# Modulation products with the weights as the stationary side: scale, shift and gate by channel instead of by row

## The chip, the cores and the metric

The kernel runs on one NeuronCore of a Trainium2 chip. The metric is the time of one execution on the device in microseconds (us), taken as the median of several runs. Engines are named as in the profile: PE is TensorE's matmul side, PEld its loads of the stationary operand, DVE is VectorE, ACT is ScalarE, POOL is GpSimd, and SPq is the sequencer of SyncE, which issues most of the transfers.

## The reference, cut to what matters

One layer of a hybrid backbone runs over 128 context tokens and 1024 latent tokens, with 1024 channels. Each of the two groups has one modulation vector (`c_ctx` for context, `c` for latents), and everything the change touches comes out of these few lines:

```python
ada = jax.nn.silu(mod) @ p['ada_w'] + p['ada_b']      # (1024) @ (1024, 3072)
shift, scale, gate = jnp.split(ada, 3, -1)            # 1024 values each
h = rms_norm(x, p['g_pre']) * (1.0 + scale) + shift
z = h @ p['w_in']                                     # (tokens, 1024) @ (1024, 4096)
...                                                   # three mixers on z, concatenated to `out`
x = x + gate * rms_norm(out, p['g_post'])
```

All data is float32. `ada_w` is 12 MB, `w_in` 16 MB.

## The kernel before, in words

Channels stand on the 128 partitions and tokens on the free axis, as `hT[channel in tile, tile k of 8, token]`. The normalised input is made by transposing `x` on TensorE and applying scale and shift per partition on the way out of PSUM, so scale and shift are needed by channel: `scl` and `shf` are tiles of 128 partitions by (8 channel tiles, 2 groups).

**Start.** SyncE loads small vectors as rows of `va` (list `VEC_ROWS`), and the first 2048 columns of `ada_w` as eight pieces of 1 MB into a ring of three slots; a piece is loaded once the piece three before it was used (`s_wu`). TensorE takes the silu of the two modulation vectors, `smod`, as the stationary side (128 partitions by 2 columns) and streams 512 columns of the piece against it: four products per piece, 32 in all (L541). A float32 product is executed in two passes, and the trace lists each pass. The result stands in PSUM as two rows (one for each group) of 2048 values. VectorE adds `ada_b` (L672), loaded for this into both rows, TensorE transposes the two rows piece by piece (16 transposes, L549) into 128 partitions by 32 values, and VectorE makes `shf` (L675) and `scl` (L676), which release `s_sc`. [...] On TensorE, two transposes of the vectors (L545, L546) stand between the products and L549; on VectorE, the copies of the vectors (L661 to L669) stand ahead of L672.

**Input.** TensorE transposes `x` (L558, 24 PSUM banks); the first four banks don't wait for `s_sc`. ScalarE writes the rounded input from each bank (L465, waits for `s_sc`), VectorE writes the full one (L683), and VectorE or POOL takes the difference (L687, L421).

**Projection.** 32 tiles of 128 output channels are computed, each of three column blocks times eight channel tiles times three products (L609, L610, L611), from rounded and rest parts of weights and input; tile `j` and tile `j+1` use PSUM banks 0 to 2 and 3 to 5. Two tiles share one 1 MB piece of `w_in`.

**Gate.** The last 1024 columns of `ada_w` are four more pieces in the same ring. After tiles 3, 5, 7 and 9 TensorE works off one of them: `smod` is stationary again, two rows of 1024 values accumulate in banks 6 and 7 (L626, four products or eight passes for each piece). At tile 10 VectorE adds `ada_b` and multiplies by `g_post` on two rows (L773, L774), SyncE stores the two rows contiguously in DRAM (L349), and at the end of the kernel they are read back, spread over all partitions. The source tile of this store lies where the short convolution writes, so VectorE waits for the store (`s_gst`) before the first convolution of tile 12 (L731).

**Rest.** The mixers follow (chunked scan from about 556 us) and the output projection.

Of the kernel before, what the change touches and what calls it, by code (L numbers as in the profile page):

```python
# [25 lines left out]
ALU = mybir.AluOpType  # L26
# [4 lines left out]
P = 128  # L31
# [20 lines left out]
_n = 0  # L52
for _name, _rows in (("c_ctx", 8), ("c", 8), ("g_pre", 8), ("conv_b_bias", 2), ("ln_b_g", 2), ("ln_b_b", 2),
                     ("mu", 14), ("w0", 8), ("a0", 8), ("k_k", 4), ("k_a", 4), ("r_k", 4), ("gn_g", 4),
                     ("gn_b", 4), ("conv_a", 6)):
    VEC_ROWS[_name] = (_n, _rows)
    _n += _rows
N_VEC = _n
# [33 lines left out]
def hybrid_step_kernel(nc, x_prompt, x_sample, c, state_rwkv, c_ctx, ada_w, ada_b, g_pre, g_post, w_in,  # L92
# [3 lines left out]
    with ctx:  # L96
# [43 lines left out]
        omu = sb("omu", 14)  # L140
        shf = sb("shf", KT, 2)
        scl = sb("scl", KT, 2)
        small = sb("small", 36)
        epst = sb("epst", 4)
        lvl = sb("lvl", LEVELS, C)
# [57 lines left out]
        xa, ya = rT, zc[:, 16:18, :]  # L203
        va, vb = raw[:, 0, 0:P], raw[:, 0, P:2 * P]
        junk = kn[:, 16:16 + D_MODEL]
        spare = rT.rearrange("p a w -> p (a w)")
        row, adab = spare[0:2, 0:2048], spare[0:2, 2048:4096]
        grow, gpost = zc[0:2, 16, 0:D_MODEL], zc[0:2, 17, 0:D_MODEL]
        blocks = raw[:, 1, 0:7 * P].rearrange("p (l j) -> p l j", l=7)
        triw = nsum[:, 0:4 * P].rearrange("p (l j) -> p l j", l=4)  # L210
        ss, rs = small[:, 0:9], small[:, 9:18]
# [9 lines left out]
        s_vec = sem1("vectors_landed")  # L221
        s_w2 = sem1("lora_landed")
        s_x = [sem1(f"x_landed_{i}") for i in range(3)]
        s_adab = sem1("ada_b_landed")
        s_wl = [sem1(f"weights_landed_{i}") for i in range(RING)]
        s_wu = sem1("weights_used")
        s_wh = sem1("weights_rounded")
# [1 line left out]
        s_hf = sem1("hT_copied_full")  # L229
        s_hs = [sem1("hT_rest_by_pool"), sem1("hT_rest_by_dve")]  # L230
        s_gu = sem1("gate_weights_used")
        s_gr = sem1("gate_row_ready")
        s_gst = sem1("gate_row_stored")
        s_const = sem1("constants_built")
        s_pool = sem1("pool_chain")
        s_dve = sem1("dve_chain")
# [3 lines left out]
        s_vc = sem1("vectors_copied")  # L240
        s_tm = sem1("tanh_of_modulation")
        s_smod = sem1("silu_of_modulation")
        s_row = sem1("ada_rows_copied")
        s_at = sem1("ada_transposed")
        s_sc = sem1("scale_shift_ready")
        s_ss = sem1("squares_summed")
        s_ms = sem1("mean_square_ready")
# [53 lines left out]
        with nc.Block() as block:  # L301
            @block.sync
            def _(sp):
                def flat(a):
                    names = "abcd"[:len(a.shape)]
                    return a if len(names) == 1 else a.rearrange(f"{' '.join(names)} -> ({' '.join(names)})")

                def load_ada(k):
                    sp.dma_start(ring[:, k % RING, :], ada_w[0, k * P:(k + 1) * P, 0:2048]).then_inc(s_wl[k % RING], 16)

                given = {"c_ctx": c_ctx, "c": c, "g_pre": g_pre, "conv_b_bias": conv_b_bias, "ln_b_g": ln_b_g,
                         "ln_b_b": ln_b_b, "mu": mu, "w0": w0, "a0": a0, "k_k": k_k, "k_a": k_a, "r_k": r_k,
                         "gn_g": gn_g, "gn_b": gn_b, "conv_a": conv_a}
                for name, (r0, n) in VEC_ROWS.items():
                    sp.dma_start(va[r0:r0 + n, :], flat(given[name]).rearrange("(r p) -> r p", p=P)).then_inc(
                        s_c if name in ("c_ctx", "c") else s_vec, 16)
                    if name == "c":
                        for k in range(RING):
                            load_ada(k)
                sp.dma_start(vb[0:N_CB, :], conv_b.rearrange("a j (h p) -> (a j h) p", p=P)).then_inc(s_vec, 16)  # L320

                def spill(first, tiles, ready, count, spilled):
                    sp.wait_ge(ready, count)
                    sp.dma_start(mix_dram[first:first + 2].rearrange("m p w -> p m w"), tiles).then_inc(spilled, 16)

                for n, (kind, k) in enumerate(LOADS):
                    if n >= RING:
                        before, m = LOADS[n - RING]
                        used, per = {"ada": (s_wu, 1), "gate": (s_gu, 1), "z": (s_z, 2)}[before]
                        sp.wait_ge(used, per * (m + 1))  # L330
                    slot = ring[:, n % RING, :]
                    if kind == "ada":
                        if k >= RING:
                            load_ada(k)
                    elif kind == "gate":
                        sp.dma_start(slot.rearrange("p (k n) -> p k n", k=2),
                                     ada_w[0, 2 * k * P:2 * (k + 1) * P, 2048:3072].rearrange("(k p) n -> p k n", p=P)).then_inc(s_wl[n % RING], 16)
                    else:
                        at = 256 * PIECES[k][1]
                        sp.dma_start(slot.rearrange("p (k n) -> p k n", k=KT),  # L340
                                     w_in[0, :, at:at + 256].rearrange("(k p) n -> p k n", p=P)).then_inc(s_wl[n % RING], 16)
                    if n == 0:
                        for s in range(2):
                            sp.dma_start(adab[s:s + 1, :], ada_b[:, 0:2048]).then_inc(s_adab, 16)
                            sp.dma_start(grow[s:s + 1, :], ada_b[:, 2048:3072]).then_inc(s_adab, 16)
                            sp.dma_start(gpost[s:s + 1, :], g_post).then_inc(s_adab, 16)
                    if (kind, k) == ("z", GATE_AFTER + GATES + 2):
                        sp.wait_ge(s_gr, 1)
                        sp.dma_start(gate_dram, grow).then_inc(s_gst, 16)  # L349
                    if (kind, k) == ("z", 4):  # L350
                        spill(4, T[:, 4:6, :], s_gc, 2, s_sg)
                    if (kind, k) == ("z", 5):
                        spill(6, T[:, 6:8, :], s_gc, 4, s_sg)
                    if (kind, k) == ("z", MIX0 // 2 + RING):
                        spill(0, ya, s_ya, 2, s_sa)
                    if (kind, k) == ("z", MIX0 // 2 + RING + 1):
                        spill(2, T[:, 6:8, :], s_yb, 2, s_sb)
                sp.wait_ge(s_gst, 16)
                sp.wait_ge(s_sg, 32)
                sp.wait_ge(s_sa, 16)  # L360
                sp.wait_ge(s_sb, 16)
# [170 lines left out]
            def _(pe):  # L532
# [4 lines left out]
                mods = smod[:, :].rearrange("p (s k) -> p k s", k=KT)  # L537
                for k in range(KT):
                    pe.wait_ge(s_wl[k % RING], 16 * (k // RING + 1))
                    for b in range(4):  # L540
                        last = pe.matmul(ps[0:2, b, :], mods[:, k, :], ring[:, k % RING, 512 * b:512 * b + 512],  # L541
                                         start=(k == 0), stop=(k == KT - 1))
                    last.then_inc(s_wu, 1)
                pe.wait_ge(s_vec, 16 * (len(VEC_ROWS) - 1))
                pe.transpose(ps[:, 6, 0:N_VEC], va[0:N_VEC, :], eye[0:N_VEC, 0:N_VEC]).then_inc(s_vt, 1)  # L545
                pe.transpose(ps[:, 7, 0:N_CB], vb[0:N_CB, :], eye[0:N_CB, 0:N_CB]).then_inc(s_vt, 1)  # L546
                pe.wait_ge(s_row, 1)
                for m in range(16):
                    last = pe.transpose(ps[:, 4, 2 * m:2 * m + 2], row[:, P * m:P * m + P], eye[0:2, 0:2])  # L549
                last.then_inc(s_at, 1)  # L550
                pe.wait_ge(s_xn, 9)
                for n, (k, at, w, i0, _) in enumerate(HT_BANKS):
                    if n == 4:
# [38 lines left out]
                for j in range(len(TILES)):  # L592
# [27 lines left out]
                    if j % 2 and 0 <= g < GATES:  # L620
                        n = LOADS.index(("gate", g))
                        pe.wait_ge(s_wl[n % RING], 16 * (n // RING + 1))
                        for k in (2 * g, 2 * g + 1):
                            for b in range(2):
                                at = D_MODEL * (k % 2) + 512 * b
                                last = pe.matmul(ps[0:2, 6 + b, :], mods[:, k, :], ring[:, n % RING, at:at + 512],  # L626
                                                 start=(k == 0), stop=(k == KT - 1))
                        last.then_inc(s_gu, 1)
                pe.wait_ge(s_kr, 1)
                for a in range(PAIRS):  # L630
# [8 lines left out]
            def _(dve):  # L639
# [18 lines left out]
                for i in range(9):  # L658
# [9 lines left out]
                dve.tensor_scalar(oka[:, :], cols("k_a"), -0.5, 1.0, ALU.mult, ALU.add)  # L668
                dve.tensor_scalar(omu[:, :], cols("mu"), -1.0, 1.0, ALU.mult, ALU.add)  # L669
                dve.wait_ge(s_wu, KT)  # L670
                dve.wait_ge(s_adab, 96)
                dve.tensor_tensor(row, ps[0:2, 0:4, :].rearrange("p b n -> p (b n)"), adab, ALU.add).then_inc(s_row, 1)  # L672
                dve.wait_ge(s_at, 1)
                cols4 = ps[:, 4, 0:32].rearrange("p (m s) -> p m s", s=2)
                dve.tensor_copy(shf[:, :, :], cols4[:, 0:KT, :])  # L675
                dve.scalar_tensor_tensor(out=scl[:, :, :], in0=cols4[:, KT:, :], scalar=1.0,  # L676
                                         in1=cols("g_pre").unsqueeze(2).to_broadcast([P, KT, 2]),
                                         op0=ALU.add, op1=ALU.mult).then_inc(s_sc, 1)
                dve.wait_ge(s_sc, 1)
# [88 lines left out]
                for j, kind in enumerate(TILES):  # L768
                    h, z = j % 2, zbanks(j)
                    i = j - TILES.index(kind)  # L770
                    if j == 2 * (GATE_AFTER + GATES):
                        dve.wait_ge(s_gu, GATES)
                        link(dve.tensor_tensor(grow, ps[0:2, 6:8, :].rearrange("p b n -> p (b n)"), grow, ALU.add))  # L773
                        dve.tensor_tensor(grow, grow, gpost, ALU.mult).then_inc(s_gr, 1)  # L774
                    if kind in ("u1", "gb", "cg", "bg", "ga", "gc"):
                        dve.wait_ge(s_z, j + 1)
                    if kind == "u1":
# [7 lines left out]
                    elif kind == "cg":  # L785
                        dve.wait_ge(s_xa, h + 1)
                        dve.tensor_tensor(as3(xa[:, h, :]), as3(xa[:, h, :]), z, ALU.mult).then_inc(s_cx, 1)
                        dve.wait_ge(s_cx, h + 1)
                        dve.wait_ge(s_gst, 16)
                        conv_a_half(h)  # L790
                    elif kind == "bg":
                        dve.tensor_tensor(as3(ya[:, h, :]), as3(ya[:, h, :]), z, ALU.mult).then_inc(s_bg, 1)
# [1017 lines left out]
```

## Time and profile before

| | |
|---|---|
| Median of three runs | 1237.46 us (1235.92 to 1238.48) |
| Time of the profiled execution | 1235.28 us |
| Its span in the profile | 1233.6 us |
| PE / PEld busy | 91% / 82% of the span |
| DVE / ACT / POOL busy | 55% / 32% / 30% |
| Granted TensorE clock, mean | 0.965 of full |

[...]

### The profile page before, as it was taken

The numbers are of one execution on the slowest core, as the hardware profiler recorded it, in microseconds if no ns is written. First come the engines' busy times: TensorE is split into PE (matmuls) and PEld (weight loads), VectorE is DVE, ScalarE is ACT, GpSimd is POOL, SyncE is SP. The second block draws the span as 40 slices with busy tenths as digits, with TensorE's granted clock in tenths as the row PEclk, the third lists the DMA queues.
The fourth block names the chain that finished last, engine by engine and source line by source line (L and its number), as shares of the span: only waits on it lengthen the run. The fifth ranks groups of instructions, "written<-read, shape, count | busy, mean of one in ns | idle before, by whom it ended". The sixth has DMA issues, their size and how long they took to land. (4 is left out here: it accounts for less than half of the span.)

```text
span 1233.6 us, 36488 instructions
## 1 busy us (share of the span) xinstructions
PE 1126.9 (91%) x16691; PEld 1009.9 (82%) x16691; DVE 683.0 (55%) x937; ACT 394.3 (32%) x706; POOL 373.8 (30%) x326
## 2 busy tenths in 40 slices
PE   4869998999889999995899999999999999869997
PEld 0369887899869988975899999999999999646686
DVE  0561004948746222255677777778787877374542
ACT  3331100101113233223354344444434443253321
POOL 6161111111303222313333334334534444041110
PEclk9979998999989999997899999999999999979999
DMA  9501233211102201000000000000000000180121
GB/s 375 174 1 35 69 108 107 69 35 44 60 1 73 79 29 35 1 1 10 3 4 13 4 3 4 4 4 3 4 4 4 4 3 4 63 315 35 69 103 52
DMA packets 29974, 61.76 MB, mean 50 GB/s; under 512 B 3296, under 2 KB 21364, under 8 KB 28666
## 3 DMA queue, kind: packets, MB, share of 16 engines
q1 hardware_dynamic: 28332, 54.17, 12.7%
q10 hardware_dynamic: 1488, 5.24, 1.1%
q8 instruction: 132, 2.16, 0.7%
q14 instruction: 22, 0.18, 0.1%
HBM read 49.68 MB, written 9.73 MB: 48 GB/s over the span
## 5 line engine op out<-in xcount | busy, mean ns | idle before, releaser
L609 PE MATMUL ps<-input_rounded,weights_rounded 128*128 128x386 f32 x768 | 266.3, 347 | 10.2 <-DVE zc L779 5.2
L611 PE MATMUL ps<-input_rounded,weights_rest 128*128 128x386 f32 x768 | 262.2, 341 | 0.0
L610 PE MATMUL ps<-input_rest,weights_rounded 128*128 128x386 f32 x768 | 262.2, 341 | 0.0
L1261 POOL TENSOR_TENSOR arena<-arena,lvl 128x512 f32<-128x512 f32 x108 | 136.3, 1275 | 206.9 <-DVE arena L1340 105.9
L609 PEld LDWEIGHTS ps<-input_rounded,weights_rounded 128*128 128x128 f32 x768 | 147.0, 191 | 18.4 <-issue 12.6
L610 PEld LDWEIGHTS ps<-input_rest,weights_rounded 128*128 128x128 f32 x768 | 146.8, 191 | 0.9 <-issue 0.6
L611 PEld LDWEIGHTS ps<-input_rounded,weights_rest 128*128 128x128 f32 x768 | 146.9, 191 | 0.0
L412 POOL TENSOR_TENSOR weights_rest<-arena,weights_rounded 128x2048 fp32r<-128x2048 f32 x16 | 75.6, 4722 | 209.8 <-ACT weights_rounded L458 209.8
L1014 PE MATMUL ps<-arena 64*64 64x64 f32 x2880 | 103.2, 221 | 17.6 <-DVE arena L1358 16.4
L1014 PEld LDWEIGHTS ps<-arena 64*64 64x64 f32 x2880 | 94.0, 137 | 20.7 <-DVE arena L1358 20.7
L1006 PE MATMUL ps<-arena 64*64 64x64 f32 x2880 | 104.1, 221 | 6.2 <-issue 3.4
L1006 PEld LDWEIGHTS ps<-arena 64*64 64x64 f32 x2880 | 95.0, 136 | 11.8 <-issue 7.7
L804 DVE SCALAR_TENSOR_TENSOR zc<-arena,hmu,zc 128x1156 f32<-128x1156 f32 x14 | 41.4, 2958 | 107.1 <-POOL arena L432 107.1
L1191 ACT ACTIVATE arena<-ps 128x512 f32<-128x512 f32 x90 | 52.8, 587 | 122.2 <-DVE arena L1362 114.5
L1362 DVE STREAM_TRANSPOSE arena<-ps 128x512 f32<-128x512 f32 x72 | 51.4, 714 | 65.7 <-PE ps L1014 65.7
L970 PE MATMUL ps<-arena 64*64 64x128 f32 x1152 | 72.7, 276 | 8.1 <-DVE arena L1334 8.1
L1358 DVE TENSOR_TENSOR arena<-eyes,ps 128x512 f32<-128x512 f32 x90 | 61.5, 683 | 31.4 <-PE ps L1006 31.4
L432 POOL TENSOR_TENSOR arena<-arena 128x1156 f32<-128x1156 f32 x14 | 30.3, 2163 | 155.5 <-ACT arena L518 152.8
L721 DVE SCALAR_TENSOR_TENSOR zc<-zc,cb 128x113 f32<-128x113 f32 (+14 forms) x120 | 73.0, 650 | 1.8
L970 PEld LDWEIGHTS ps<-arena 64*64 64x64 f32 x1152 | 66.0, 138 | 8.4 <-DVE arena L1334 8.3
L458 ACT ACTIVATE weights_rounded<-arena 128x2048 fp32r<-128x2048 f32 x16 | 30.6, 1915 | 98.8 <-DMA arena<-in_w_in 52.9
L1340 DVE TENSOR_TENSOR arena<-ps,tri 128x512 f32<-128x512 f32 x72 | 49.4, 686 | 11.9 <-PE ps L970 9.2
(227 smaller groups left out, 1958.4 us busy)
## 6 DMA issues: line engine op xcount, KB each, us to landing
arena<-in_w_in SPq DMA_DIRECT2D x16, 1024.0 KB, 5.4
arena<-in_ada_w SPq DMA_DIRECT2D x12, 1024.0 KB, 6.8
mix_scratch<-zc SPq DMA_DIRECT2D x4, 1158.0 KB, 9.2
out<-arena SPq DMA_DIRECT2D x9, 512.0 KB, 2.6
zc<-in_x_sample ACTq DMA_DIRECT2D x2, 2048.0 KB, 20.5
zc<-in_w_out SPq DMA_DIRECT2D x4, 1024.0 KB, 8.4
arena<-in_x_sample SPq DMA_DIRECT2D x8, 512.0 KB, 3.3
zc<-mix_scratch SPq DMA_DIRECT2D x1, 2316.0 KB, 18.2
```

The source lines that it names most:

```text
L412: pool.tensor_tensor(w_rest[:, LOADS.index(("z", p)) % RING, :], slot, w_round[:, p % 2, :].bitcast(F32), ALU.subtract).then_inc(s_wo1, 1)
L609: pe.matmul(o, w_hi[:, k, cut], hi_of_h[:, k, cols_b], start=(k == 0), stop=False)
L610: pe.matmul(o, w_hi[:, k, cut], lo_of_h[k][:, cols_b], start=False, stop=False)
L611: last = pe.matmul(o, w_lo[:, k, cut], hi_of_h[:, k, cols_b], start=False, stop=(k == KT - 1))
L721: done = dve.scalar_tensor_tensor(out=o[:, a:b], in0=x[:, a + off * step:b + off * step], scalar=w, in1=o[:, a:b], op0=ALU.mult, op1=ALU.add)
L970: last = pe.matmul(ps[r, 4 + 2 * slot + d, P * a:P * a + P], BK[r, d, a, slot, :], QK[n % 2][r, d, a, :, :], start=True, stop=True)
L1006: last = pe.matmul(bank(0)[r, d, a, :], U[r, d, a, :], X[r, d, a, :], start=True, stop=True)
L1014: last = pe.matmul(bank(1)[r, d, a, :], PX[r, d, a, :], Y[r, d, a, :], start=True, stop=True)
L1191: act.activation(Y if l < LEVELS - 1 else YF, bank(1), ACT.Copy).then_inc(q_Y, 1)
L1261: pool.tensor_tensor(flat(Um[l % 3]), TA[n % 2][:, :, :, 0, :].rearrange("p d a c -> p (d a) c"), lvl[:, l, :].unsqueeze(1).to_broadcast([ ...
L1358: dve.tensor_tensor(flat(PX), eye8(), flat(bank(0)), ALU.subtract).then_inc(q_F, 1)
L1362: dve.transpose(flat(X), flat(bank(1))).then_inc(q_X, 1)
```

## The change

The two operands of the modulation's products swap their parts. A block of 128 by 128 weights becomes the stationary side and the two columns of `smod` stream against it, so that the 128 output channels of the block come out on the partitions. A piece takes 16 products instead of four at the start, and the gate 16 (8 for each channel tile) instead of four for each piece. The two rows, their transposes and the row-wise additions go away; `ada_b` and `g_post` are loaded as further rows of `va`, come out by channel with the other vectors, and are added or multiplied on 128 partitions. The gate stands by channel in `gcol`, and two stores write it to DRAM element by element. `gcol` has memory of its own; the wait of tile 12 is kept, for both stores.

```diff
-                     ("gn_b", 4), ("conv_a", 6)):
+                     ("gn_b", 4), ("conv_a", 6), ("ada_b", 24), ("g_post", 8)):
...
-                    if n == 0:
-                        for s in range(2):
-                            sp.dma_start(adab[s:s + 1, :], ada_b[:, 0:2048]).then_inc(s_adab, 16)
-                            sp.dma_start(grow[s:s + 1, :], ada_b[:, 2048:3072]).then_inc(s_adab, 16)
-                            sp.dma_start(gpost[s:s + 1, :], g_post).then_inc(s_adab, 16)
                     if (kind, k) == ("z", GATE_AFTER + GATES + 2):
                         sp.wait_ge(s_gr, 1)
-                        sp.dma_start(gate_dram, grow).then_inc(s_gst, 16)
+                        for s in range(2):
+                            sp.dma_start(gate_dram[s].rearrange("(m p) -> p m", p=P), gcol[:, :, s],
+                                         allow_slow_non_contiguous=True).then_inc(s_gst, 16)
...
                 for k in range(KT):
                     pe.wait_ge(s_wl[k % RING], 16 * (k // RING + 1))
-                    for b in range(4):
-                        last = pe.matmul(ps[0:2, b, :], mods[:, k, :], ring[:, k % RING, 512 * b:512 * b + 512],
-                                         start=(k == 0), stop=(k == KT - 1))
+                    for m in range(2 * KT):
+                        last = pe.matmul(ps[:, 4, 2 * m:2 * m + 2], ring[:, k % RING, P * m:P * m + P], mods[:, k, :],
+                                         start=(k == 0 and m == 0), stop=(k == KT - 1), skip_group_check=True)
                     last.then_inc(s_wu, 1)
...
-                pe.wait_ge(s_row, 1)
-                for m in range(16):
-                    last = pe.transpose(ps[:, 4, 2 * m:2 * m + 2], row[:, P * m:P * m + P], eye[0:2, 0:2])
-                last.then_inc(s_at, 1)
...
                         for k in (2 * g, 2 * g + 1):
-                            for b in range(2):
-                                at = D_MODEL * (k % 2) + 512 * b
-                                last = pe.matmul(ps[0:2, 6 + b, :], mods[:, k, :], ring[:, n % RING, at:at + 512],
-                                                 start=(k == 0), stop=(k == KT - 1))
+                            for m in range(KT):
+                                at = D_MODEL * (k % 2) + P * m
+                                last = pe.matmul(ps[:, 6, 2 * m:2 * m + 2], ring[:, n % RING, at:at + P], mods[:, k, :],
+                                                 start=(k == 0 and m == 0), stop=(k == KT - 1), skip_group_check=True)
                         last.then_inc(s_gu, 1)
...
                 dve.wait_ge(s_wu, KT)
-                dve.wait_ge(s_adab, 96)
-                dve.tensor_tensor(row, ps[0:2, 0:4, :].rearrange("p b n -> p (b n)"), adab, ALU.add).then_inc(s_row, 1)
-                dve.wait_ge(s_at, 1)
-                cols4 = ps[:, 4, 0:32].rearrange("p (m s) -> p m s", s=2)
-                dve.tensor_copy(shf[:, :, :], cols4[:, 0:KT, :])
-                dve.scalar_tensor_tensor(out=scl[:, :, :], in0=cols4[:, KT:, :], scalar=1.0,
+                ada_bias = cols("ada_b").unsqueeze(2).to_broadcast([P, 3 * KT, 2])
+                link(dve.tensor_tensor(modc[:, :, :], ps[:, 4, 0:4 * KT].rearrange("p (m s) -> p m s", s=2),
+                                       ada_bias[:, 0:2 * KT, :], ALU.add))
+                dve.tensor_copy(shf[:, :, :], modc[:, 0:KT, :])
+                dve.scalar_tensor_tensor(out=scl[:, :, :], in0=modc[:, KT:, :], scalar=1.0,
                                          in1=cols("g_pre").unsqueeze(2).to_broadcast([P, KT, 2]),
                                          op0=ALU.add, op1=ALU.mult).then_inc(s_sc, 1)
...
                         dve.wait_ge(s_gu, GATES)
-                        link(dve.tensor_tensor(grow, ps[0:2, 6:8, :].rearrange("p b n -> p (b n)"), grow, ALU.add))
-                        dve.tensor_tensor(grow, grow, gpost, ALU.mult).then_inc(s_gr, 1)
+                        link(dve.tensor_tensor(gcol[:, :, :], ps[:, 6, 0:2 * KT].rearrange("p (m s) -> p m s", s=2),
+                                               ada_bias[:, 2 * KT:, :], ALU.add))
+                        dve.tensor_tensor(gcol[:, :, :], gcol[:, :, :],
+                                          cols("g_post").unsqueeze(2).to_broadcast([P, KT, 2]), ALU.mult).then_inc(s_gr, 1)
...
-                        dve.wait_ge(s_gst, 16)
+                        dve.wait_ge(s_gst, 32)
```

## Rows read from the trace of the kernel before

**Rows 1.** The page: busy time and share of each engine over the span.

```profile
PE 1126.9 (91%) x16691; PEld 1009.9 (82%) x16691; DVE 683.0 (55%) x937; ACT 394.3 (32%) x706; POOL 373.8 (30%) x326
```

**Rows 2.** Timeline of PE, 0 to 70 us: start, duration, count, idle before and releaser.

```profile
10.22 12.78 PE L541 MATMUL ps<-arena,smod 128*2 128x512 f32 x24 [5.02 <-DMA arena<-in_ada_w]
28.65 18.97 PE L541 MATMUL ps<-arena,smod 128*2 128x512 f32 x40 [5.65 <-DMA arena<-in_ada_w]
47.56 0.30 PE L545 MATMUL ps<-eye,arena 86*128 86x86 f32 x1
50.92 1.15 PE L549 MATMUL ps<-eye,zc 2*128 2x2 f32 x16 [2.87 <-DVE zc L672]
```

**Rows 3.** Timeline of DVE and ACT around the end of the modulation's products.

```profile
48.60 2.27 DVE L672 TENSOR_TENSOR zc<-ps,zc 2x2048 f32<-2x2048 f32 x1
52.11 0.17 DVE L675 COPY shf<-ps 128x16 f32<-128x16 f32 x1 [1.24 <-PE ps L549]
52.20 0.16 DVE L676 SCALAR_TENSOR_TENSOR scl<-ps,vec 128x16 f32<-128x16 f32 x1
...
52.43 0.80 ACT L465 ACTIVATE input_rounded<-ps,shf,scl 128x128 fp32r<-128x128 f32 x2 [18.59 <-DVE scl L676]
```

**Rows 4.** Timeline of SyncE's queue: the later pieces of the first load.

```profile
16.17 21.52 SPq L309 DMA_DIRECT2D arena<-in_ada_w  x5
```

**Rows 5.** Loads of the stationary side by shape: count, then busy time, mean ns.

```profile
L961 PEld LDWEIGHTS ps<-arena,a2s 128*128 128x128 f32 x144 | 18.1, 198 | 0.0
```

**Rows 6.** Timeline of PEld around two groups of float32 products with 128x128 weights.

```profile
581.49 0.97 PEld L961 LDWEIGHTS ps<-arena,w2s 128*128 128x128 f32 x8
582.37 0.97 PEld L961 LDWEIGHTS ps<-arena,a2s 128*128 128x128 f32 x8
...
558.13 1.78 PEld L961 LDWEIGHTS ps<-arena,w2s 128*128 128x128 f32 x8 [5.78 <-POOL arena L1249]
559.79 1.58 PEld L961 LDWEIGHTS ps<-arena,a2s 128*128 128x128 f32 x8
```

**Rows 7.** Stretches: length, busy PE PEld DVE ACT POOL (records), granted clock, DMA share, GB/s.

```profile
25.00:32.00 7.00, 3.35 (x4) 0.47 (x5) 0.00 (x0) 4.29 (x7) 0.00 (x0) 0.51 0.84 347
32.00:48.00 16.00, 16.00 (x39) 3.26 (x37) 6.55 (x12) 1.80 (x4) 0.00 (x0) 1.00 0.76 244
48.00:52.40 4.40, 1.53 (x21) 1.46 (x20) 3.12 (x10) 0.00 (x0) 0.00 (x0) 1.00 0.89 315
52.40:55.80 3.40, 3.40 (x18) 3.10 (x17) 2.74 (x9) 3.37 (x9) 1.21 (x3) 0.51 0.00 0
...
79.00:82.40 3.40, 0.00 (x0) 0.00 (x0) 3.31 (x4) 0.00 (x0) 2.05 (x3) 1.00 0.00 0
...
83.20:86.80 3.60, 3.60 (x14) 3.60 (x13) 0.00 (x0) 0.00 (x0) 3.55 (x1) 0.53 0.00 0
...
558.00:561.00 3.00, 2.84 (x13) 2.87 (x14) 0.68 (x1) 0.53 (x3) 0.00 (x0) 0.50 0.29 66
580.00:584.00 4.00, 3.59 (x66) 3.40 (x68) 2.18 (x4) 0.87 (x3) 0.98 (x1) 1.00 0.00 0
```

**Rows 8.** Timeline of PE at the last piece of the gate.

```profile
225.98 3.60 PE L626 MATMUL ps<-arena,smod 128*2 128x512 f32 x8
229.50 0.45 PE L609 MATMUL ps<-input_rounded,weights_rounded 128*128 128x386 f32 x1
```

**Rows 9.** Timeline of DVE and of SyncE's queue from tile 10 to tile 12.

```profile
240.54 1.21 DVE L773 TENSOR_TENSOR zc<-ps,zc 2x1024 f32<-2x1024 f32 x1
...
269.31 0.82 DVE L731 TENSOR_SCALAR zc<-zc,cah 128x1158 f32<-128x1158 f32 x1
...
243.03 0.26 SPq L349 DMA_DIRECT2D gate_scratch<-zc  x1
```

**Rows 10.** The longest wait of PE, 86 to 540 us: total, times, longest.

```profile
PE ps L569 <- DVE zc L721: 5.9, 1, 5.9
```

**Rows 11.** The page, transfer queues: packets, MB, share of 16 engines' span.

```profile
q1 hardware_dynamic: 28332, 54.17, 12.7%
```

More of the change, by code:

```diff
@@ L142, in hybrid_step_kernel @@
         scl = sb("scl", KT, 2)
+        modc = sb("modc", 2 * KT, 2)
+        gcol = sb("gcol", KT, 2)
         small = sb("small", 36)
@@ L205, in hybrid_step_kernel @@
         junk = kn[:, 16:16 + D_MODEL]
-        spare = rT.rearrange("p a w -> p (a w)")
-        row, adab = spare[0:2, 0:2048], spare[0:2, 2048:4096]
-        grow, gpost = zc[0:2, 16, 0:D_MODEL], zc[0:2, 17, 0:D_MODEL]
         blocks = raw[:, 1, 0:7 * P].rearrange("p (l j) -> p l j", l=7)
@@ L223, in hybrid_step_kernel @@
         s_x = [sem1(f"x_landed_{i}") for i in range(3)]
-        s_adab = sem1("ada_b_landed")
         s_wl = [sem1(f"weights_landed_{i}") for i in range(RING)]
@@ L231, in hybrid_step_kernel @@
         s_gu = sem1("gate_weights_used")
-        s_gr = sem1("gate_row_ready")
-        s_gst = sem1("gate_row_stored")
+        s_gr = sem1("gate_columns_ready")
+        s_gst = sem1("gate_stored")
         s_const = sem1("constants_built")
@@ L242, in hybrid_step_kernel @@
         s_smod = sem1("silu_of_modulation")
-        s_row = sem1("ada_rows_copied")
-        s_at = sem1("ada_transposed")
         s_sc = sem1("scale_shift_ready")
@@ L312, in _ @@
                          "ln_b_b": ln_b_b, "mu": mu, "w0": w0, "a0": a0, "k_k": k_k, "k_a": k_a, "r_k": r_k,
-                         "gn_g": gn_g, "gn_b": gn_b, "conv_a": conv_a}
+                         "gn_g": gn_g, "gn_b": gn_b, "conv_a": conv_a, "ada_b": ada_b, "g_post": g_post}
                 for name, (r0, n) in VEC_ROWS.items():
@@ L357, in _ @@
                         spill(2, T[:, 6:8, :], s_yb, 2, s_sb)
-                sp.wait_ge(s_gst, 16)
+                sp.wait_ge(s_gst, 32)
                 sp.wait_ge(s_sg, 32)
```

## The prediction

> **What bounds the kernel now.** I read the page first. PE is busy 91% of the span and no other engine over 55% [rows 1]; that is an average, so the next question is where the changed work lies. The timeline of PE gives the places. The start is a chain: products of the modulation from 10.22 us, a pause for the fourth piece until 28.65, products until 47.56, then the two vector transposes, the addition on VectorE, 16 transposes, and the projection's input from about 52 [rows 2, 3]. Until `scl` is ready nothing of the input can leave PSUM: ScalarE waited 18.59 us for it and went on at 52.43 [rows 3]. From 86 to 540 us PE waits 5.9 us at most at a time [rows 10], so a delay of the start, or of PE in the gate's pieces, comes out at the end almost one for one. The reader should see that neither place is a matter of VectorE's or the transfers' share: what counts is when `s_sc` comes, and how long PE stays away from the tiles four times.
>
> **The start, PE's side.** Before: 64 passes of 512 columns. After: 8 pieces of 16 products of 2 passes, 256 passes, each with a load of 128 columns and a stream of 2. The stream is nearly nothing; what a pass costs is the load. The nearest rows are L961, float32 with 128x128 weights: from the first load of one group of eight to the first of the next is 582.37 - 581.49 = 0.88 us, 0.110 us a pass, where the granted clock is 1.00, and 559.79 - 558.13 = 1.66 us, 0.21 us a pass, where it is 0.50 [rows 6, 7]. These passes also stream 128 columns, and the streams lie beside the loads; mine can't be dearer for their stream. From above a load that overlaps with nothing would cost its whole listed duration, 0.198 us [rows 5], which I hold unlikely since eight of them are started in 0.88 us. So a piece costs 32 x 0.110 = 3.5 us at full clock and 32 x 0.21 = 6.7 us at half. Before, a piece at full clock was eight passes, 3.52 us for the gate's (225.98 to 229.50) [rows 8]. The swap gains nothing on PE: four times the passes at a quarter of the price. All now turns on the clock.
>
> **The clock.** The old passes of 512 columns got it back: it was at half from about 25 to 32 us, after the pause that began near 23, and was at full speed from 32 to 48 [rows 2, 7]. (The kernel's first passes ran at half speed too: 24 took 12.78 us where 24 x 0.43 are 10.3 [rows 2], which is six passes of 0.86 us, until about 15 us.) After the products it fell: in 48 to 52.4 PE had 3 us of idleness and then the 16 transposes L549, each a load of 128 columns and a stream of 2, and it was at half from 52.4 to 55.8, where it came back under transposes with 128-column streams [rows 2, 7]. L549 is the only work in this trace of the shape that the change brings (256 passes at the start and 128 at the gate, against 16), and the clock fell 0.4 us behind it; but the idleness before it may have done that alone. So no row settles whether a long stretch of loads with hardly any stream is granted the full clock. I take it that it isn't, because the one sample points that way.
>
> **The start, summed.** At half clock throughout: 256 x 0.21 = 53.8 us from 10.2, so the last load starts at 64.0 and its result is there about 64.3. The transfers don't hold this up: the fourth piece landed by 28.65 although it was issued at 16.17 [rows 2, 4], and would now be wanted at 10.2 + 3 x 6.7 = 30.4. Against 47.56 that is 16.7 us later. Behind it the change saves: from L545's start the copies of the vectors took 1.04 us until L672 began at 48.60 [rows 2, 3]; they stay. L672 (2.27), its way to PE, L549 (1.15) and the way back took until 52.11, 3.5 us; in their place stands one addition on 128 partitions by 32 values, by L675 some 0.17 us and 0.05 until the next [rows 3]. Net 3.3 us saved. The start comes 16.7 - 3.3 = 13.4 us later. The larger set of vector rows (118 instead of 86) and two small loads for six lie under the first pieces' transfer, since the next piece is only issued at 16.17, when the first is used [rows 4].
>
> **The gate.** Each piece is again 32 passes, 3.5 us at full clock, as before: nothing by itself. But if loads don't hold the clock, it may fall in or behind each piece. What that costs has a row: PE stood still for 3.4 us and more until 82.4, as long as a gate piece, and from 83.2 to 86.8 the clock was 0.53 [rows 7]. A stretch of 3.4 us at half speed loses 1.7 us of work. Four times 1.7 is 6.8 us. From below nothing (the clock stays up through the piece); from above the rest of a piece runs at half too, 3.5 us each, 14 us. I take 6.8. VectorE's part shrinks (L773 and L774, 1.2 us each on two rows, become two of 0.2), with no one waiting: at nothing.
>
> **The gate's store.** Two stores of 1024 values, 4 bytes each, replace one of two 4 KB rows. It goes out after 240.54 and is wanted at 269.31 [rows 9]: 27 us of cover. The page gives 12.7% of 16 engines over 1233.6 us for 28332 packets, 0.088 us each of one engine [rows 11]; 2048 of them on 16 engines are 11 us. Hidden, at nothing, unless the small writes cost more than twice that. SyncE's next load of weights is only due at tile 12's end, and has the ring's depth ahead of it. [...]
>
> **Sum.** 13.4 + 6.8 = 20.2 us. The profiled execution took 1235.28 us and would take 1255.5; the median of the runs shown lies 2.2 us above it, so I forecast 1257.7, say 1258.
>
> **The rivals.**
>
> *The clock stays full under loads (the other side).* The mechanism is at the start: PE is occupied without a gap from 10.2 to 48 as before. Priced by the rows: half speed until about 15 us (22 passes), the rest of three pieces (74 x 0.110 = 8.1) until 23.1; the pause; half from 28.65 to 32 (16 passes), then 144 x 0.110 = 15.8, so the last load ends about 47.9 and the products end 0.3 us later than before. The 3.3 us saved remain: 3.0 us gained, gate nothing, 1234.5. For it: transposes with 128-column streams, at half speed with loads between, brought the clock up by 55.8 [rows 7]. Against it: the fall right behind L549. It decides if the clock in 32 to 48 us reads 1.00. [...]
>
> *The start loses, the gate doesn't.* Clock at half in the start's long stretch, but at full through the gate's short ones. 13.4 us alone: 1251. It is the lower part of my case.
>
> *The store is late.* If element writes cost four times the mean packet, 45 us, VectorE would begin the convolution of tile 12 some 18 us late. It is idle only part of that time, and PE is held up once a tile's reader is over a tile (12.7 us) late: 5 us and more on top of either case. Against it: the 11 us above.
>
> *Loads overlap nothing.* 256 x 0.198 = 51 us even at full clock, as slow as my case by another road; at half twice that, 1290 and over. Against it: rows 6.
>
> **How the numbers follow.** Half clock at the start, with what it takes at the gate: 0.63, own range 1250 to 1268 (gate 0 to 14 us, and 2 us for where the clock's later falls come to lie, about the spread of the three runs). Full clock: 0.27, 1232 to 1237. The store late 0.04, loads that overlap nothing 0.03, the rest 0.03 (a clock that comes and goes, between the two). Both signs hold much of the chance, so the range must reach over both: 1232 to 1268. A measurement of this kernel can tell 0.2%, 2.5 us. The full-clock case at 3.0 us gained falls on both sides of that bound: 0.17 faster, 0.10 no difference. All others are slower: 0.73.
>
> **What the changed profile would show.** The granted clock in 32 to 48 us: 0.50 for my case. The distance of L541's loads: 0.21 us (0.11 for the rival, 0.2 at clock 1.00 if they don't overlap). The last of them: about 64 us, or 48. From L545 to `scl`: 1.5 us instead of 4.8. The four gate pieces: 3.5 us each and the clock behind them 0.5 for some 3.4 us. The store's landing before 269 plus the delay of the start. I am wrong if the full clock is granted to loads, or if a pass of 2 columns costs something that L961 hides in its 128-column stream.

## The result: 1.5% slower, by the clock

| | before | after |
|---|---|---|
| Median, us | 1237.97 (1235.92 to 1240.09, 4 runs) | 1257.09 (1255.27 to 1258.66, 4 runs) |
| Profiled execution / its span, us | 1235.28 / 1233.6 | 1255.27 / 1253.5 |
| Ratio to before | | 1.0154, 95% interval 1.0129 to 1.0178 |

The forecast was 1258. The profile after, first the page. To compare with [rows 1, 11]:

```profile
PE 1155.7 (92%) x16963; PEld 1076.5 (86%) x16963; DVE 680.1 (54%) x937; ACT 394.5 (31%) x706; POOL 372.8 (30%) x326
...
q1 hardware_dynamic: 30448, 54.16, 12.6%
```

The page hardly shows what happened: PE's share of the span is one point higher, and the mean granted clock, a share of full speed, is 0.965 in both. The timeline of PE shows the start (the line numbers have moved: L534 stands for L541, L538 for L545, L547 for L558, L598 for L609, L615 for L626):

```profile
10.17 54.75 PE L534 MATMUL ps<-smod,arena 128*128 128x2 f32 x256 [5.02 <-DMA arena<-in_ada_w]
64.78 0.44 PE L538 MATMUL ps<-eye,arena 118*128 118x118 f32 x1
...
87.03 0.66 PE L598 MATMUL ps<-input_rounded,weights_rounded 128*128 128x386 f32 x1 [0.80 <-POOL input_rest L414]
```

and that of VectorE its end, which answers to [rows 3]:

```profile
66.05 0.18 DVE L661 TENSOR_TENSOR modc<-ps,vec 128x32 f32<-128x32 f32 x1
66.26 0.17 DVE L663 COPY shf<-modc 128x16 f32<-128x16 f32 x1
66.35 0.17 DVE L664 SCALAR_TENSOR_TENSOR scl<-modc,vec 128x16 f32<-128x16 f32 x1
```

The pause for the fourth piece is gone [rows 2], because the products are now slower than the transfers: 256 passes stand (64.50 - 10.14) / 255 = 0.213 us apart, from the start of the first load to that of the last. `scl` starts at 66.35 instead of 52.20, 14.15 us later, and the first product of tile 0 comes 14.1 us later than before (there at 72.91).

Why a pass costs 0.213 us there is seen beside the same passes at the gate. Loads of the stationary side, by shape, 0 to 260 us (count, then busy time, mean ns):

```profile
L534 PEld LDWEIGHTS ps<-smod,arena 128*128 128x128 f32 x256 | 54.7, 333 | 5.1 <-issue 5.1
...
L615 PEld LDWEIGHTS ps<-smod,arena 128*128 128x128 f32 x128 | 15.0, 192 | 0.0
```

One instruction with one shape has a mean of 333 ns at the start and 192 ns at the gate; 0.33 and 0.19 us are also what L961's loads take at the two levels of the clock [rows 5, 6]. The gate pieces themselves took as long as before. Timeline of PEld at the first one:

```profile
144.57 3.72 PEld L615 LDWEIGHTS ps<-smod,arena 128*128 128x128 f32 x32
148.20 0.19 PEld L598 LDWEIGHTS ps<-input_rounded,weights_rounded 128*128 128x128 f32 x1
...
149.22 0.33 PEld L598 LDWEIGHTS ps<-input_rounded,weights_rounded 128*128 128x128 f32 x1
149.54 0.33 PEld L599 LDWEIGHTS ps<-input_rest,weights_rounded 128*128 128x128 f32 x1
```

32 passes in 3.63 us, 0.113 each. (From start to start: the group is listed for 3.72 us, as the records of loads in a row overlap, here the last with the next by 0.09.) A microsecond behind them the loads of the tile turn from 0.19 to 0.33 us: the clock fell. By stretches, with the columns of [rows 7]:

```profile
10.00:65.00 55.00, 54.83 (x257) 54.80 (x257) 6.44 (x11) 10.68 (x18) 10.34 (x40) 1.00 0.64 233
...
149.20:152.60 3.40, 3.40 (x12) 3.40 (x12) 0.00 (x0) 0.00 (x0) 0.00 (x0) 0.50 0.90 283
180.00:183.40 3.40, 3.40 (x13) 3.40 (x12) 0.00 (x0) 0.00 (x0) 0.00 (x0) 0.51 0.78 198
210.60:214.00 3.40, 3.40 (x13) 3.40 (x12) 0.00 (x0) 0.00 (x0) 0.00 (x0) 0.50 0.90 204
...
244.80:248.20 3.40, 3.40 (x12) 3.40 (x12) 3.33 (x5) 1.39 (x1) 0.00 (x0) 0.50 0.93 293
```

Behind each of the four pieces (144.74, 175.22, 205.69 and 241.36 us, 3.6 us each; the last fall begins at that piece's very end) stand 3.4 us at half clock, with 12 or 13 products listed, where 3.4 us at 1.00 have 21 (152.8 to 156.2 us). The first row is the trap of this trace: the granted clock reads 1.00 from 10 to 65 us, while every duration in it is that of half. The column prints 1.00 up to the first fall that it shows, in this execution at 80.9 us. The way back to full speed, which must lie ahead of that fall, can be seen only in the work: 11 loads of L547 are listed from 68 to 70 us and 17 from 70 to 72. The mean of 0.965 counts the 55 us as full, too. In experiment e9 the first fall shown lies at 18.4 us, ahead of nearly all the passes, which makes their level readable; its time is much the same as after's (1256.33 us), and its mean clock reads 0.941.

The delay, read off the starts of the same work in both traces: `scl` 14.15 us, tile 0 14.1, the gate pieces 14.05, 15.45, 16.8 and 15.4, the layer norm's first product 16.8 (341.4 to 358.2), the scan's first 16.7 (558.1 to 574.8), the scan's last group of L961 19.0 (1017.1 to 1036.1), the span 19.9.

### The profile page after: what moved, and what is told of

Same layout as the page of the kernel before. It is cut to its first block and busy times, and to the rows that moved or that the text cites. A ratio compares the mean times of both kernels' runs of the same rounds, so it can differ in the third digit from the quotient of the medians.

```text
span 1253.5 us, 37028 instructions
## 1 busy us (share of the span) xinstructions
PE 1155.7 (92%) x16963; PEld 1076.5 (86%) x16963; DVE 680.1 (54%) x937; ACT 394.5 (31%) x706; POOL 372.8 (30%) x326
## 5 line engine op out<-in xcount | busy, mean ns | idle before, releaser
L598 PE MATMUL ps<-input_rounded,weights_rounded 128*128 128x386 f32 x768 | 269.0, 350 | 7.5 <-DVE zc L769 3.4
L600 PE MATMUL ps<-input_rounded,weights_rest 128*128 128x386 f32 x768 | 265.1, 345 | 0.0
L599 PE MATMUL ps<-input_rest,weights_rounded 128*128 128x386 f32 x768 | 264.9, 345 | 0.0
L598 PEld LDWEIGHTS ps<-input_rounded,weights_rounded 128*128 128x128 f32 x768 | 149.3, 194 | 12.1 <-issue 8.1
L1004 PE MATMUL ps<-arena 64*64 64x64 f32 x2880 | 103.8, 221 | 18.9 <-DVE arena L1348 16.8
L534 PE MATMUL ps<-smod,arena 128*128 128x2 f32 x256 | 54.7, 353 | 5.0 <-DMA arena<-in_ada_w 5.0
```

What stands on the lines that cost most here:

```text
L534: last = pe.matmul(ps[:, 4, 2 * m:2 * m + 2], ring[:, k % RING, P * m:P * m + P], mods[:, k, :], start=(k == 0 and m == 0), stop=(k == KT ...
L598: pe.matmul(o, w_hi[:, k, cut], hi_of_h[:, k, cols_b], start=(k == 0), stop=False)
L599: pe.matmul(o, w_hi[:, k, cut], lo_of_h[k][:, cols_b], start=False, stop=False)
L600: last = pe.matmul(o, w_lo[:, k, cut], hi_of_h[:, k, cols_b], start=False, stop=(k == KT - 1))
L1004: last = pe.matmul(bank(1)[r, d, a, :], PX[r, d, a, :], Y[r, d, a, :], start=True, stop=True)
```

## The experiments

Eleven kernels; the kernel before ran in rounds beside them, at a median of 1237.27, 1238.04 and 1237.63 us in the three groups e1 to e4, e5 to e8 and e9 to e11. Theory K: a stretch of loads with 2-column streams is not granted the full clock. Rival O: 0.213 us is the price of such a pass at any clock. Rival S: only the start matters. The line of the stretched product differs between the kernels, but it always names `smod`.

**e1, the start alone, and e2, the gate alone.** e1 gives the gate back its old form:

```diff
-                            for m in range(KT):
-                                at = D_MODEL * (k % 2) + P * m
-                                last = pe.matmul(ps[:, 6, 2 * m:2 * m + 2], ring[:, n % RING, at:at + P], mods[:, k, :],
+                            for b in range(2):
+                                at = D_MODEL * (k % 2) + 512 * b
+                                last = pe.matmul(ps[0:2, 6 + b, :], mods[:, k, :], ring[:, n % RING, at:at + 512],
...
-                        for s in range(2):
-                            sp.dma_start(gate_dram[s].rearrange("(m p) -> p m", p=P), gcol[:, :, s],
+                        sp.dma_start(gate_dram, grow).then_inc(s_gst, 16)
```

> Only the start has the new products; the gate is as before (rows, 512-column streams, one row-wise store). Theory K (a stretch of 128-column loads with 2-column streams is not granted the full clock): the start's passes stand 0.213 us apart, scale is ready 14.1 us later than before, the clock does not fall behind the four gate pieces, and the time is that of before plus 14, about 1252. Rival S (the falls behind the gate pieces cost nothing, since other falls of before go away for them, and all of the loss is the start's): the time is that of the whole change, 1257. Rival O (0.213 us is what such a pass costs at any clock): the start as in K, so it is not told apart here.

Measured: 1251.82 us, ratio 1.0123 (1.0105 to 1.0142), 14.6 us more than before. The passes take 54.74 us as in the change, and no fall stands behind the gate pieces: 140 to 150, 170 to 182, 200 to 210 and 238 to 246 us are at 1.00.

e2 gives the start its old form (`row`, `adab`, L549 and their semaphores back) and keeps the new gate with its two stores:

```diff
-                    for m in range(2 * KT):
-                        last = pe.matmul(ps[:, 4, 2 * m:2 * m + 2], ring[:, k % RING, P * m:P * m + P], mods[:, k, :],
+                    for b in range(4):
+                        last = pe.matmul(ps[0:2, b, :], mods[:, k, :], ring[:, k % RING, 512 * b:512 * b + 512],
```

> Only the gate has the new products and the two element-wise stores; the start is as before. Theory K: passes 0.110 us apart, a fall of the clock to half for 3.4 us behind each of the four pieces, together 6.8 us of work, less what before loses by a fall of its own near 210 us (up to 3): 1241 to 1245. Rival S: no difference from before, 1238.

Measured: 1242.89 us, ratio 1.0052 (1.0033 to 1.0071), 5.6 us more. The clock fell at 133.4, 164.1, 194.8 and 232.4 us, at the end of the first piece (129.92 to 133.59) and less than 1 us behind the others, for 3.4 us each. Rival S falls: the gate costs something of its own. The two parts add up within their intervals: 14.6 + 5.6 = 20.2 us, against 19.1 of the whole.

**e3, e4 and e5, longer streams behind the same loads.** The same blocks are loaded, in the same number of passes; the moving side is the two columns of `smod` repeated 64, 16 or 32 times, and only the first copy is read. With 128 columns the results need four banks, so the first transposes of the input wait for `s_sc` too.

```diff
-                        last = pe.matmul(ps[:, 4, 2 * m:2 * m + 2], ring[:, k % RING, P * m:P * m + P], mods[:, k, :],
-                                         start=(k == 0 and m == 0), stop=(k == KT - 1), skip_group_check=True)
+                        at = 128 * (m % 4)
+                        last = pe.matmul(ps[:, 0 + m // 4, at:at + 128], ring[:, k % RING, P * m:P * m + P],
+                                         mods[:, k, :].unsqueeze(1).to_broadcast([P, 64, 2]),
+                                         start=(k == 0 and m % 4 == 0), stop=(k == KT - 1), skip_group_check=True)
```

> The whole change with the same loads and the same number of passes, but every pass streams 128 columns instead of 2 (the two columns of smod 64 times over; the first copy is used). The first input transposes wait for scale too. Theory K, if the clock comes with longer streams: passes 0.11 us apart from 15 us on, no fall behind the gate pieces, scale ready about 3 us before that of before, 1235. Rival O: passes stay 0.21 us apart at the start or get dearer by the stream, 1257 or more. If the clock does not come with 128 columns either, the start costs as in the change, 1257.

Measured: 1235.72 us, ratio 0.9984 (0.9972 to 0.9996). The timeline of PE for e3:

```profile
10.02 12.33 PE L535 MATMUL ps<-smod,arena 128*128 128x128 f32 x96 [4.89 <-DMA arena<-in_ada_w]
27.87 20.76 PE L535 MATMUL ps<-smod,arena 128*128 128x128 f32 x160 [5.52 <-DMA arena<-in_ada_w]
48.47 0.27 PE L540 MATMUL ps<-eye,arena 118*128 118x118 f32 x1
```

and a stretch of it:

```profile
34.00:48.00 14.00, 14.00 (x127) 14.00 (x126) 6.26 (x10) 1.12 (x2) 0.00 (x0) 1.00 0.80 257
```

127 passes in 14 us are 0.110 us each, with 64 times as many columns streamed in each: the pass that does more is the cheaper one. No fall stands behind the gate pieces, of which the first begins at 128.70 us:

```profile
128.00:134.00 6.00, 6.00 (x47) 6.00 (x47) 1.36 (x1) 1.14 (x1) 0.00 (x0) 1.00 0.58 189
```

The stretches 157 to 166, 186 to 195 and 223 to 232 us, with the other three pieces, read 1.00 as well. All that the change lost is back. `scl` starts at 49.78, 2.4 us ahead of before: from the first vector transpose to `scl` it is now 1.3 us instead of 4.6, and the products end 0.9 us later (the transposes start at 48.47 instead of 47.56).

> As the one before with 32 columns in each pass. Theory K does not say which streams are enough: either the clock at the start is full from about 15 us (1235) or it stays at half (1257); the gate pieces may differ from the start in this. Rival O: 1257 whatever the columns.

Measured: 1256.44 us, ratio 1.0159 (1.0138 to 1.0180), in start and gate like the change itself: 256 passes in 54.80 us, and four falls behind the pieces (146.6 to 149.8, 177.3 to 180.5, 208.0 to 211.2 and 245.5 to 248.7 us read 0.50).

> The whole change with 64 columns streamed in each pass. 32 columns left the clock at half in the start (1256.4), 128 brought it to full (1235.7); nothing says which side 64 falls on. If the clock comes: 1235; if not: 1256.

Measured: 1251.19 us, ratio 1.0105 (1.0084 to 1.0127). The expectation took the answer for one of two, and it was a third: with 64 columns the start stays at half (256 passes in 54.85 us), while at the gate, where the clock is at full already, it is held; no fall stands behind the four pieces (144.5 to 152, 174 to 182, 204 to 212 and 241 to 250 us read 1.00). The time is that of e1 (1251.82). The two kernels share the start; e1 stores the gate as two rows, e5 element by element, so the new stores cost nothing that shows. e4, with the same start, the same stores and the four falls, took 1256.44: what the gate costs goes with the falls.

**e6, other work between the same passes.**

```diff
+                        if m % 4 == 3:
+                            pe.matmul(ps[:, 0, :], eye[:, :], eye[:, :].unsqueeze(1).to_broadcast([P, 4, P]),
+                                      start=True, stop=True)
```

> The whole change with its 2-column passes, plus one product of 512 columns on constants behind every fourth product of the start (32 in all, added work whose result is used by nothing). Theory K: the clock comes up at about 15 us although the useful passes are the same, and these stand 0.11 us apart; a piece then takes 3.5 + 4 x 0.86 = 7.0 us and the whole start about as long as in the change (65 us), with the clock at full behind it. Rival O (such a pass costs 0.21 at any clock): a piece takes 6.8 + 3.4 = 10.2 us and scale comes 25 us later than in the change.

Measured: 1310.92 us, ratio 1.0588 (1.0564 to 1.0613). My expectation was wrong: I had taken it from theory K that long streams in between would bring the clock, and it did not come. (The clock column reads 1.00 here too, from 10 to 120 us; it is the price of known work that tells the level.) Timeline of PE for e6, near the end of the products:

```profile
102.52 1.71 PE L534 MATMUL ps<-smod,arena 128*128 128x2 f32 x8
104.09 2.05 PE L537 MATMUL ps<-eye 128*128 128x512 f32 x2
105.93 1.71 PE L534 MATMUL ps<-smod,arena 128*128 128x2 f32 x8
```

From the first of two passes of 512 columns to the next 2-column one are 105.93 - 104.09 = 1.84 us; eight such passes took 3.52 us at full clock [rows 8], so two would be 0.88. It is the price at half, and each of the 64 loads of the added products is listed at 333 ns. The run doesn't separate K from O, since the clock was at half in it throughout.

**e9, the clock brought up ahead of the passes.**

```diff
+                for _ in range(7):
+                    pe.matmul(ps[:, 3, :], eye[:, :], eye[:, :].unsqueeze(1).to_broadcast([P, 4, P]),
+                              start=True, stop=True)
                 for k in range(KT):
```

> The whole change with its 2-column passes; seven products of 512 columns on constants stand ahead of the first piece, one after the other (added work, result used by nothing), so that the clock is at full when the useful passes begin, some 6 us later than in the change. Theory K: the first passes stand 0.11 us apart, within some microseconds the clock falls, with the fall on the record, and from there they stand 0.21 apart to the end; the time is 1257 to 1262. Rival O: 0.21 us from the first pass on, with a clock of 1.00 beside it. Third way: the clock stays at full to the end of the products, then the start is at most 3 us later than before, 1240.

Measured: 1256.33 us, ratio 1.0160 (1.0144 to 1.0175). The stretches of e9; the added products ended at about 15 us, and the record has a fall at 18.4 us:

```profile
15.00:17.00 2.00, 2.00 (x21) 2.00 (x19) 0.00 (x0) 0.72 (x1) 1.62 (x7) 1.00 1.01 403
...
19.00:72.00 53.00, 52.98 (x246) 51.97 (x247) 11.04 (x32) 12.10 (x23) 4.68 (x21) 0.50 0.55 192
```

and the loads within them, by the timeline of PEld:

```profile
15.77 1.31 PEld L537 LDWEIGHTS ps<-smod,arena 128*128 128x128 f32 x11
...
24.28 5.45 PEld L537 LDWEIGHTS ps<-smod,arena 128*128 128x128 f32 x25
```

From the first of eleven loads to the last are 1.31 - 0.19 = 1.12 us, 0.11 us a pass. After the fall the 25 loads give (5.45 - 0.33) / 24 = 0.213. The same instruction in the same loop, without a gap: rival O falls, and theory K is shown. The time lies just under the 1257 to 1262 us expected. The loads began at full clock, lost it 3.5 us later and didn't get it back until 73 us, under the transposes of the input.

**e7, e8, e10 and e11, keeping the clock on purpose.** e7 is e3 with the vectors' transposes and copies in the pause before the fourth piece, and five products of 512 columns on constants behind them; e8 adds four such products in the wait within tile 0; e10 has the five products ahead of the transposes; e11 is the kernel before with both fillings alone. The fillings as they stand in e10:

```diff
                 for k in range(KT):
+                    if k == RING:
+                        for _ in range(5):
+                            pe.matmul(ps[:, 5, :], eye[:, :], eye[:, :].unsqueeze(1).to_broadcast([P, 4, P]),
+                                      start=True, stop=True)
+                        pe.wait_ge(s_vec, 16 * (len(VEC_ROWS) - 1))
+                        pe.transpose(ps[:, 6, 0:N_VEC], va[0:N_VEC, :], eye[0:N_VEC, 0:N_VEC]).then_inc(s_vt, 1)
+                        pe.transpose(ps[:, 7, 0:N_CB], vb[0:N_CB, :], eye[0:N_CB, 0:N_CB]).then_inc(s_vt, 1)
...
+                        if j == 0 and b == 1:
+                            pe.wait_ge(s_hf, 20)
+                            for _ in range(4):
+                                pe.matmul(ps[:, 3, :], eye[:, :], eye[:, :].unsqueeze(1).to_broadcast([P, 4, P]),
+                                          start=True, stop=True)
```

> 128-column streams as in e3; besides, the two transposes of the vectors and VectorE's copies of them are moved ahead of the fourth piece, into the pause, and five products of 512 columns on constants fill the rest of the pause (work whose result is used by nothing). Theory K: the clock no longer falls in the pause, which saves the 2.8 us that e3 lost between 27.9 and 33.4 at half, and the chain behind the products is shorter by about 1 us: scale 3.5 to 4 us before e3, time 1232. Against it: if the fourth piece lands before the filling ends, part of it is lost again, and the loads of the later pieces may become the bound (1234 to 1236).

Measured: 1235.24 us, ratio 0.9982 (0.9968 to 0.9995), no better than e3. The objection came true, by another way than I had named. Timeline of PE for e7:

```profile
25.72 0.32 PE L534 MATMUL ps<-eye,arena 118*128 118x118 f32 x1 [2.95 <-DMA arena<-in_conv_b]
...
26.18 6.25 PE L537 MATMUL ps<-eye 128*128 128x512 f32 x10
32.27 18.08 PE L542 MATMUL ps<-smod,arena 128*128 128x128 f32 x160
```

The transposes waited 2.95 us for the last of the small loads, so that the filling began only at 26.18. The clock fell all the same, at 27.4 us, and the filling, slower by that (6.25 us, in e10 4.45), held the fourth piece until 32.27 instead of 27.87.

> As e7, and four more products of 512 columns on constants in the 3.5 us in which PE waits for the input's rests within tile 0. Theory K: no half-speed stretch behind that wait (81.2 to 84.6 us in e3), 1.7 us less again: 1230. If the falls of the clock come elsewhere instead, no difference from e7.

Measured: 1232.28 us, ratio 0.9953 (0.9939 to 0.9968), 3.0 us less than e7 in the same group, where 1.7 were expected. The half-speed stretch behind the wait in tile 0 (e7: 82.0 to 85.4 us at 0.50) is gone: 80 to 90 us read 1.00. In the traces this is worth 1.1 us (the layer norm's first product starts at 338.76 instead of 339.90); the rest arises later and is not explained.

> As e8, but the five products on constants stand ahead of the two vector transposes, which in e7 and e8 waited 2 to 3 us for a small transfer and so pushed the filling into the fourth piece. The fourth piece starts at 28 instead of 32 us and the clock does not fall in the pause: scale 4 us before e8, the projection's first tile at 68, time 1228 to 1230. If the pieces behind are held up by their transfers: as e8, 1232.

Measured: 1230.43 us, ratio 0.9943 (0.9931 to 0.9956), the fastest of all, 7.2 us below before. The fourth piece starts at 27.90 (the 160 passes from there take 18.18 us, 0.11 each), `scl` at 46.43, and the first product of tile 0 at 67.64, 5.3 us ahead of before.

> The kernel before with the same two fillings and nothing of the change. It tells how much of the gain of e10 is the filling's: if e10 gains 3 us from the operands' side and the rest from the clock, this one comes out about 3 to 4 us behind e10, near 1233.

Measured: 1235.47 us, ratio 0.9984 (0.9975 to 0.9993), 2.2 us below before and 5.0 behind e10, where 3 to 4 were expected. The first filling gave this kernel next to nothing: its first product of tile 0 starts at 72.82, before's at 72.91. So some two of e10's 7.2 us would be had without the change, by the second filling; the rest comes with the operands' swap at a kept clock, the filled pause and the earlier vectors, which I didn't take apart.

## Why the prediction was right

**The passes.** Priced at 0.110 and 0.21 us by L961; measured 0.113 at the gate, 0.110 in e3, and 0.213 at the start. The differences are in the third digit: 256 x 0.003 = 0.8 us at the start, of which 0.5 show (the first vector transpose was summed at 64.3 us and stands at 64.78).

**The clock.** The step on which all hung, taken on one sample (the 16 transposes L549) at 0.63. It held at the start (e9 shows the fall) and at all four gate pieces. But the sample did not bear the choice, and that it came out right was in good part luck. In e11 the same 16 transposes stand behind the same wait for the row-wise addition, from 49.97 us on, and the clock fell ahead of them. Stretches of e11, with the columns of [rows 7]:

```profile
47.20:49.20 2.00, 0.00 (x0) 0.00 (x0) 2.00 (x7) 0.00 (x0) 0.00 (x0) 1.00 0.98 293
49.20:49.90 0.70, 0.00 (x0) 0.00 (x0) 0.70 (x1) 0.00 (x0) 0.00 (x0) 0.53 1.04 427
```

PE did nothing in either stretch, so idle time alone can bring this fall, which is the doubt that the prediction named and set aside.

Nor did an engine without gaps have the full clock for that alone: in e9 PE was busy for 52.98 of 53.00 us at 0.50. Under the old 512-column products (0.43 us a pass from 32 to 46.6 us of before) and the 128-column ones of e3 (0.110 us) the work ran at full speed, likewise without gaps.

**The sign I named for it was wrong.** I said the granted clock would read 0.50 in 32 to 48 us. It reads 1.00, as everywhere ahead of the fall at 80.9 us. The durations told the level, the clock column didn't. The first passes of before show the same thing (0.86 us a pass until about 15 us and 0.43 from there, beside a column that reads 1.00), and I drew no lesson from it.

**The chain behind the products.** 1.5 us expected from the vector transposes to `scl`; from 64.78 to 66.52 it is 1.74, as the transposes too ran at half (L539 is listed for 0.36 us, the same transpose before, L546, for 0.27). Together with the passes the start was 14.15 us late instead of 13.4.

**The gate.** Four falls of 3.4 us, 6.8 us of work, were expected, and the falls are there. What they cost up to the layer norm is less: the delay grows from 14.1 to 16.8, by 2.7 us. Before had a low stretch of its own from 209.6 to 216.4 us, of which after has half (227.8 to 231.2), and the wait for L779 in it is 3.4 instead of 5.2 us: 14.1 + 6.8 - 1.7 - 1.8 = 17.4. By itself the gate costs 5.6 us in the medians (e2).

**Behind the layer norm.** The delay grows by another 3.1 us, from 16.8 to the 19.9 of the span, and the sum had no term for that. It isn't the change's alone. e3, which lost nothing at start and gate, is 2.4 us ahead of before at the layer norm (338.96) and 1.0 behind at the end (a span of 1234.6); e11, without any part of the change, is as far ahead there (339.00) and 0.3 behind at the end. Nor is the clock the reason for all of it. The delay is 17.1 us at an addition on VectorE (612.25 before, 629.36 after) and 19.0 at the last group of L961, and in between both traces have the full clock:

```profile
600.00:1017.00 417.00, 401.17 (x11606) 392.94 (x11603) 318.34 (x503) 180.66 (x415) 173.59 (x169) 1.00 0.02 4
617.00:1036.00 419.00, 402.19 (x11608) 393.59 (x11605) 318.83 (x503) 180.75 (x415) 172.31 (x169) 1.00 0.02 4
```

The first line is before, the second after. So the sum of 20.2 us met the measured 19.9 by luck: the gate was 4.1 too dear in it and the start 0.75 too cheap, and 3.1 us that it did not have made up the rest.

**The store.** 11 us estimated, hidden. Issues of transfers after:

```profile
gate_scratch<-gcol SPq DMA_DIRECT2D x2, 4.0 KB, 10.0
```

Both were issued from 256.4 on, landed in 10.0 us (median) and were wanted at 286.2. The 11 us stood on one packet for each element, which was my assumption and in no row. The page lists 2116 packets more on the queue than before, which agrees with one for each of the 2048 elements.

**The rivals.** The full clock (0.27) is what e3 shows once the streams are long: 1235.7 where the rival had 1234.5. The start alone: its condition, a full clock through and behind the gate's short stretches, is refuted by the four falls; its price is borne out by e1, which gives the gate its old form, 1251.8 where it said 1251. Loads that overlap nothing: refuted by 0.110 us a pass. The late store: the stores had landed some 19 us before they were wanted. What stays open is why the delay to this trace of before grows by 3 us behind the layer norm, with the change and without it.

## What to carry to other kernels

Turning a thin operand from stationary to moving doesn't change what the work costs here at full clock: it takes four times the passes, at 0.110 instead of 0.43 us. But it takes the long streams away, and without them the clock stayed at half in a long stretch, where every pass cost double (0.213 us), and fell behind a short one, where the products behind it paid (3.4 us at 0.50 each time). Before such a swap look for a stretch of the same shape in the trace and what the clock did behind it, and if none is there, price both levels. Where the load sets the pace anyway, streaming 128 columns behind it cost nothing (0.110 us a pass) and gave the clock back (e3).

## What was not expected

- In e6, two passes of 512 columns behind every eight short ones, about half of the time and without any gap, left the clock at half for 100 us, by the price of the passes.
- With 64 columns in each pass, a clock at full was held at the gate and a clock at half was not raised at the start (e5: 192 ns a load at the gate, 333 ns at the start).
- The granted clock in the profile reads 1.00 until the first fall that it shows, even when the engine runs at half from the start: 55 us of it here. Durations of a known instruction (0.19 or 0.33 us for a 128-column load) are the check.
- Nine products whose results nothing reads, put in two waits, make the kernel before 2.2 us faster (e11).
